# Attention branch B: pair of scores moved behind the first turn of even steps, dense pieces of odd steps split in two and two

**Profile.** How to read it: one execution, slowest core, us unless ns; L and a number is a source line. 1 busy time by engine, 2 the same in 40 slices (tenths; PEclk the granted TensorE clock), 3 DMA queues, 4 the chain that set the end, 5 groups by cost and what they waited for, 6 DMA issues and landing times.

```text
span 1349.7 us, 17653 instructions
## 1 busy us (share of the span) xinstructions
PE 1324.3 (98%) x6671; PEld 1080.1 (80%) x6671; DVE 599.0 (44%) x1166; ACT 548.0 (41%) x1075; POOL 302.5 (22%) x199
## 2 busy tenths in 40 slices
PE   8999999999999999999999999999998999999998
PEld 5788877888888778788888888888876887888887
DVE  6454555555100477786311335545444115434222
ACT  5355555553111477676311145545544113223210
POOL 4122212221322311130222413221211223213100
PEclk9999999999999999999999999999999999999999
DMA  5211112111111100000111211211101114422211
GB/s 184 74 41 41 48 33 56 51 32 51 48 47 47 49 31 16 17 25 16 49 54 47 70 55 32 63 47 32 32 24 32 47 47 141 140 77 80 70 40 39
DMA packets 25694, 71.61 MB, mean 53 GB/s; under 512 B 2921, under 2 KB 4841, under 8 KB 25490
## 3 DMA queue, kind: packets, MB, share of 16 engines
q1 hardware_dynamic: 25618, 70.57, 16.7%
HBM read 66.34 MB, written 4.23 MB: 52 GB/s over the span
## 4 chain that ended last, share of the span: by engine, by line
PE 92%; DVE 3%; ACT 3%; issue 1%; POOL 0%; ACTq 0%; DVEq 0%
PE ps L846 18%; PE ps L865 14%; PE ps L1202 12%; PE ps L1243 10%; PE ps L1400 6%; PE ps L1420 6%; PE ps L1087 6%; PE ps L885 2%; PE ps L1024 2%; PE ps L940 2%; PE ps L1172 2%; PE ps L1426 2%; PE ps L1055 1%; PE ps L1146 1%; PE ps L1122 1%
## 5 line engine op out<-in xcount | busy, mean ns | idle before, releaser
L669 POOL TENSOR_TENSOR w_lo<-stage,w_hi 128x1024 fp32r<-128x1024 f32 (+1 forms) x92 | 195.6, 2126 | 660.4 <-ACT w_hi L1470 660.4
L1470 ACT CAST w_hi<-stage 128x1024 fp32r<-128x1024 f32 (+1 forms) x92 | 86.2, 937 | 280.3 <-PE ps L846 198.8
L1982 DVE TENSOR_TENSOR pt_lo<-ps,pt_hi 128x512 fp32r<-128x512 f32 (+2 forms) x160 | 97.3, 608 | 119.0 <-ACT pt_hi L1599 76.1
L865 PE MATMUL ps<-h_hi,w_hi 128*128 128x512 f32 x272 | 110.3, 405 | 0.0
L846 PE MATMUL ps<-h_hi,w_hi 128*128 128x512 f32 x352 | 108.7, 390 | 0.0
L846 PE MATMUL ps<-h_lo,w_hi 128*128 128x512 f32 x352 | 108.5, 389 | 0.0
L846 PE MATMUL ps<-h_hi,w_lo 128*128 128x512 f32 x352 | 108.4, 389 | 0.0
L1202 PE MATMUL ps<-h_hi,w_hi 128*128 128x512 f32 x256 | 107.3, 419 | 0.0
L865 PE MATMUL ps<-h_hi,w_lo 128*128 128x512 f32 x272 | 106.2, 391 | 0.0
L865 PE MATMUL ps<-h_lo,w_hi 128*128 128x512 f32 x272 | 106.1, 390 | 0.0
L1202 PE MATMUL ps<-h_hi,w_lo 128*128 128x512 f32 x256 | 101.3, 396 | 0.0
(11 more groups left out here) (297 smaller groups left out, 2922.0 us busy)
## 6 DMA issues: line engine op xcount, KB each, us to landing
stage<-in_w_gates SPq DMA_DIRECT2D x24, 512.0 KB, 3.5
stage<-in_w_qkvg_a SPq DMA_DIRECT2D x19, 512.0 KB, 6.1
stage<-in_w_qkvg_c SPq DMA_DIRECT2D x16, 512.0 KB, 3.5
stage<-in_w_branch SPq DMA_DIRECT2D x24, 256.0 KB, 2.7
m<-in_x_tok SPq DMA_DIRECT2D x8, 512.0 KB, 7.9
y<-in_x_tok SPq DMA_DIRECT2D x8, 512.0 KB, 3.6
stage<-in_w_pg SPq DMA_DIRECT2D x16, 256.0 KB, 3.3
out<-y SPq DMA_DIRECT2D x16, 256.0 KB, 2.0
```

Of the source, the lines that this page charges most:

```text
L669: nc.gpsimd.tensor_tensor(dst, stage[:, staged, 0:width], f32(hi), ALU.subtract).then_inc(w_ready, 1)
L865: done = mm(ps[:, half_bank(T), :], w[:, slot, k * P:(k + 1) * P], h[:, k, g * SEQ:(g + 1) * SEQ], start=k == 0 and part == 0, stop=k == K ...
L1470: nc.scalar.copy(dst, stage[:, staged, 0:width]).then_inc(w_hi_done, 1)
L1982: sub = lambda out, whole, hi: nc.vector.tensor_tensor(out, whole, f32(hi), ALU.subtract)
```

**Starting point.**

| what | value |
|---|---|
| time, median of 3 runs | 1352.24 us (1352.08 to 1352.4) |
| time of the profiled execution | 1351.67 us |
| span of the profiled execution | 1349.7 us |
| PE busy | 1324.3 us (98%) |
| DVE busy | 599.0 us (44%) |
| ACT busy | 548.0 us (41%) |
| POOL busy | 302.5 us (22%) |
| chain that ended last | PE 92%, DVE 3%, ACT 3%, issue 1% |

**Computes.**

```python
def gqa_attention(q, k, v):
    def block(qb):
        logits = jnp.einsum('bqgrd,bkgd->bgrqk', qb, k).astype(jnp.float32) * scale
        p = jax.nn.softmax(logits, axis=-1).astype(v.dtype)
        return jnp.einsum('bgrqk,bkgd->bqgrd', p, v)
...
h = rms_norm(x, pre_g)
u = h @ w_in          # queries, keys, values and gates of all branches
yb = gqa_attention(qh, kh, bv) * silu(bg)
m = gates[:, :, 0] * (ya @ wa) + gates[:, :, 1] * (yb @ wb) + gates[:, :, 2] * (yc @ wc)
```

**Modification.** The scores of steps T+2 and T+3 are called inside `step_b`, behind the first turn of an even step, where they stood ahead of it. In odd steps from 3 on, of the pieces that stood between the two turns, the first two stay there and the others go behind the second turn.

```diff
+def split_odd(T, before, between, behind):
+    if T % 2 == 0 or T < 3:
+        return before, between, behind
+    pieces = [(name, unit, g, k, k + 1) for name, unit, g, first, end in between for k in range(first, end)]
+    return before, pieces[:2], pieces[2:] + behind
+
+B_TABLE = {T: split_odd(T, *parts) for T, parts in B_TABLE.items()}
...
                 _, between, behind = B_TABLE[T]
                 turn_b(T, 0)
+                if T % 2 == 0 and T + 2 < TILES_B:
+                    score_pair_b(T + 2)
                 if T % 2 == 0 and T > 0:
                     mix_b(T // 2 - 1)
                 if t == 5 and T in BACK_AT:
-                    (name, unit, g, first, end), = between
-                    project_b([(name, unit, g, first, first + 2)])
+                    project_b(between)
                     turn_back(BACK_AT[T])
-                    between = [(name, unit, g, first + 2, end)]
-                project_b(between)
+                else:
+                    project_b(between)
...
             for T in range(TILES_B):
                 project_b(B_TABLE[T][0])
-                if T % 2 == 0 and T + 2 < TILES_B:
-                    score_pair_b(T + 2)
                 step_b(T)
```

**Outcome.** The kernel now needs 0.84% more time.

| what | before | after |
|---|---|---|
| time, median | 1352.16 us (1350.96 to 1352.4, 4 runs) | 1362.74 us (1362.56 to 1364.53, 4 runs) |
| ratio, 95% interval | | 1.0084 (1.0071 to 1.0096) |
| span of the profiled execution | 1349.7 us | 1360.7 us |
| PE busy | 1324.3 us | 1326.7 us |
| branch B, first scores to last mix | 189.68 us | 199.97 us |

The kernel became slower by 10.6 us, and branch B alone grew by 10.29 us. In the kernel after, the turn of the probabilities is line L1034, the cast L1809, the subtraction L1991, the maximum L2401, the exponential L1795 and the scores L1010.

What follows compares the result with a forecast made beforehand. TensorE issues almost without gaps, so its standstill between products counts: about 13 us of new waits over some 15 odd steps, less 5 us given back, is +8 us, 1360 us, range 1352 to 1367.

Steps and rivals of the forecast that it cites:

- 13 us of new waits: Branch B's turns through PSUM bank 0: 0.6 + 0.25, near 0.9 us, for each of some 15 odd steps.
- Odd second turns: Second turn of odd steps: waits 0.6 us for VectorE's subtraction behind a 1.23 us maximum, a wait four pieces used to cover.
- Even first turns: Next even step's first turn: ScalarE's exponentials, then cast and subtraction, delay it to 574.55 against 574.3, about 0.25 us more.
- The other side: VectorE reaches most odd subtractions earlier as queues drain; waits at halved pieces nearly vanish, 4 to 5 us return: 1348 us.
- What was given back: TensorE's old waits: 2.8 us for low parts, 1.1 us for exponentials, a few tenths for small waits; about 5 us.

**Why the prediction was right, and which of its terms were not.**

The main cause of the slowdown is that a turn can't follow another through the one PSUM bank in less than 2.1 us (turn, cast, subtraction), and that the change leaves TensorE with less other work than that in most gaps of the odd steps. Where other work stands ahead of the cast or the subtraction in its engine's queue, the next turn comes later still. With the scores moved and no piece behind the odd second turn, 2.10 us passed from turn to turn although ScalarE and VectorE were free, and the kernel took 1371.26 us; with the subtraction cut to a quarter of its width, the changed kernel fell to 1354.14 us. A turn and two pieces fill 1.82 us. In the changed kernel these gaps cost 15.7 us more than before (10.6 at the first turns of even steps, 5.1 at the second turns of odd ones), and other waits gave back 6.5 us. The page titled Perfetto Trace Analysis of the Trainium skill, section Matmuls, advises that independent groups rotate through different PSUM banks so that the evacuation of one overlaps the next. What one bank costs is seen where no other work stood behind a turn: 1.74 to 1.77 us of TensorE's time lay open there until bank 0 was free again. No run here turned through a second bank, so that remedy is not shown.

- **Direction and size.** Forecast was 1360 us in a range of 1352 to 1367; measured was 1362.74 us. The forecast of 13 us of new waits less 5 us given back compares with 15.7 less 6.5 us by the trace, plus 1.1 us because the dense products come in ten more runs. So the size owes something to luck: of the new waits the second turns of odd steps were put 3.9 us too high and the first turns of even steps 6.6 us too low, and what was given back is 1.5 us more than forecast.
- **Odd second turns.** The prediction put 0.6 us of new wait on each of 15 odd steps, 9 us, with VectorE's maximum in front of the subtraction as the reason. The waits grew from 2.7 to 7.8 us, 5.1 us or 0.34 per step. The mechanism is seen in step 17, where the maximum ends at 567.96 us and the cast had ended at 567.60. The term was too large, since the step that it was read from (19) is one where queries are turned between the turns, which is cover: it waits 0.11 us, and steps 11, 15 and 23, which have the same cover, 0.11 or 0.12. Some waits were there before, too. And the waits are uneven: steps 3, 5, 7 and 9 carry 4.7 of the 7.8 us, step 3 behind other operations on VectorE and not behind the maximum.
- **Even first turns.** The prediction put 0.25 us on each, near 4 us, because ScalarE would run exponentials before the cast. The step that failed is this term: it was 10.6 us. For plain steps the size was right (0.26 us) and the reason wrong: with the exponentials put behind that cast the wait stayed at 0.26 us, and with the subtraction cut to a quarter (0.29 us for 0.69) it vanished. What was missed is that seven steps are not plain. Step 1 has no piece behind its second turn, steps 7, 9 and 11 have one, and steps 5, 13 and 21 bring queries back, which delays the cast in ScalarE's queue. The seven first turns behind them wait 8.7 us.
- **The other side.** The prediction allowed that the queues might drain in the longer even half and the waits nearly vanish. At the halved pieces this came true in part: with the scores left ahead of the even steps and only the pieces split, the second turns of odd steps waited 11.4 us, and with the scores moved 7.8. The even half did become easier: the waits of its second turns fell from 2.4 to 0.3 us and those of mixes from 1.4 to 0.0.
- **What was given back.** Forecast 5 us, measured 6.5. The waits of scores for exponentials came back as forecast (1.7 us less at the scores); the rest came from second turns of even steps, mixes, first turns of odd steps and dense pieces, while the low parts ahead of second turns of odd steps gave nothing back.

The scores put back ahead of those seven first turns took their waits away (all first turns of even steps then wait 2.2 us, not 10.6), yet the kernel gained only 3.4 us (1359.32 us), or 5.2 us at the same granted clock: the odd second turns lost 2.3 us and the other gaps 2.8. The split alone costs 6.1 us, the move alone 18.8 us, some 3 us of that at a lower clock. With the handover made shorter, the two orders still differ by 7.7 us (1354.14 and 1346.47 us), of which branch B shows 5.9, and in the changed one the even first turns of the seven steps still wait 7.1 us. How much the query return alone is worth in steps 5, 13 and 21 stays open, since moving the exponentials also made the scores wait.

**What to carry to other kernels.**

Where several results pass through one buffer, first measure the bare time from one fill to the next (here 2.1 us), and then check every gap of the schedule against it, the irregular steps by name, rather than one typical step times the count. Work that covers one wait can't cover another: moving it pays only if it comes out of a gap that has some to spare. When cover is short, a shorter handover gains in either order: the subtraction at a quarter of its width took 8.6 us off one and 6.0 us off the other. And compare runs at the same granted clock before a difference of a few us is explained: the kernel before took 1350.87 us at 1.000 and 1354.82 us at 0.996.

**What the runs showed of the hardware.**

VectorE's subtraction takes 0.69 us for 512 columns from PSUM and 0.29 us for 128, so by a line through both about 0.16 us are there at any width. The page Perfetto Trace Analysis of the Trainium skill, section Optimizing Scalar/DVE Operations, gives about 125 ns per instruction for VectorE on PSUM as engine-busy time and about twice that as profiled latency. The 0.16 us of these rows lie between the two and bear out neither as it stands.

Three of the traces have stretches of branch B at the lower of TensorE's two clock levels, 1.2 GHz, and the changed kernel's has none. In the trace of the kernel with the scores moved and the pieces whole, two pairs of scores took 2.66 and 2.86 us in such stretches (granted clock 0.50 from 473 to 476 us), and 1.59 us elsewhere.

Not expected was that one normalisation in step 1 of the changed kernel took 1.41 us where it takes 0.49 us in step 17. GpSimd was splitting weights over the same time; this is the timeline from 469.8 to 472.9 us:

```profile
468.82 2.37 POOL L679 TENSOR_TENSOR w_lo<-stage,w_hi 128x1024 fp32r<-128x1024 f32 x1 [4.65 <-ACT w_hi L1479]
...
470.06 1.41 DVE L2412 TENSOR_SCALAR spare<-spare,stat 128x512 f32<-128x512 f32 x1
470.10 0.63 PE L1034 MATMUL ps<-ident,s 128*128 128x128 f32 x4
```

VectorE's operation ends at 471.47 us, 0.28 us after GpSimd's. With the short subtraction the same normalisation took 1.81 us and again ended 0.28 us after GpSimd's operation (470.87 and 470.59 us), and the next first turn waited 1.77 us as before: there the queue of VectorE, and not the length of the subtraction, set the end. The same section of the Trainium skill says that GpSimd and VectorE share an SBUF read port and that a VectorE operation on two ports holds it as an exclusive lock; the overlap in this trace is in keeping with that, but no run here took GpSimd's work away.
